# SwiGLU down-projections in seven block products instead of eight, with the sums of weight blocks made on GpSimd

## The chip, the cores and the metric

The kernel runs on one core of a Trainium2 chip. The metric is the device time of one execution in microseconds, and the time of a kernel is the median over its runs.

## The reference

Two transformer blocks of two layers each are run on 512 tokens of width 1024, all in float32. The change touches the feed-forward part of the two layers of the second block:

```python
D_FF_2 = -(-8 * D_MODEL // (3 * 256)) * 256        # 2816

def swiglu(h, w_in, w_out):
    gu = h @ w_in                                    # 512x1024 @ 1024x5632
    return (jax.nn.silu(gu[..., :D_FF_2]) * gu[..., D_FF_2:]) @ w_out   # 512x2816 @ 2816x1024

def second_block(x, ...):
    for i in range(DEPTH):                           # DEPTH = 2
        h = rmsnorm(x, norm_mix[i])
        ...                                          # forgetting attention, then retention
        h = rmsnorm(x, norm_ffn[i])
        x = x + swiglu(h, ffn_w_in[i], ffn_w_out[i])
    return rmsnorm(x, final_norm)
```

## The kernel before, in words

Each engine has its own program, a long list of instructions in a fixed order, and the engines meet only at semaphores. SP issues the loads, ACT and GpSimd (POOL) prepare weights, PE multiplies, and DVE and ACT take results out of the PSUM banks.

**High and low parts.** A product of two float32 matrices is made of three matmuls: each operand is split into a rounded high part and a low part (the rest), and high x high, high x low and low x high are added in PSUM. So a weight tile lands in `w_raw`, ACT copies it to `w_hi` (`act_split`, L1723, which rounds), and GpSimd subtracts to get `w_lo` in four quarters of 128x512 (`split_low`, L693).

**Units and slots.** The weights come in units of 1 MB (128 partitions x 2048 values), which alternate between two slots of `w_raw`, `w_hi` and `w_lo`. The load of a unit waits until GpSimd is through with the unit two before it. ACT's copy of a unit waits until PE has finished the unit two before it. GpSimd's quarters wait for ACT's copy. PE waits for the last quarter (`pe_weights`).

**SwiGLU.** The 2816 hidden features are worked through in 11 groups of 256. A group g has a gate unit g (two blocks of 24 matmuls, banks 0 and 1), an up unit u (two blocks of 24, banks 2 and 3) and a down unit d. PE's order is gate(g), up(g), down(g-1), then the next group. ACT applies silu to the gate blocks, DVE multiplies by the up blocks (`prod`, L2687), ACT makes the high part of the product (`act_hi`, L2056) and DVE the low part (`act_lo`, L2690). The down step multiplies the group's 512 tokens x 256 features by 256x1024 of `w_out`, in 8 blocks of 128 tokens x 512 columns: 6 matmuls each (two chunks of 128 features times three), one bank each out of banks 4 to 7 in turn (`pe_tokens`, L735 to L737). DVE adds each block to the residual `x` (L2269). A block waits until DVE has emptied its bank, which is the block four earlier:

```python
for n in range(KC):                                  # KC = 8
    if n >= 4 or gs[0]:
        pe.wait_ge(*m.upto(f"{t}_acc", along(i, [KC * g + n - 3 for g in gs])))
    pe_tokens(m, b[4 + n % 4][:, :], ..., 2, n // 2, 512, 512 * (n % 2)).then_inc(m.sem("blocks_done"), 1)
```

The last two groups, 9 and 10, are done after all gates and ups in an order of their own (`pe_last_groups`), in which the first block of group 10 needs ACT's copy of its weights first and the low quarters later. The SwiGLU stage appears twice, as `sw0` and `sw1`.

Of the kernel before, what the change touches and what calls it, by code (L numbers as in the profile page):

```python
# [25 lines left out]
G2 = FF2 // 256  # L26
RH, RDK, RDV = 4, 256, 512
# [189 lines left out]
def plan():  # L217
# [94 lines left out]
for _n, (_name, _dmas) in enumerate(UNITS):  # L312
# [14 lines left out]
    ("swiglu", ("sw0", "sw1"), {"silu": 2 * G2, "prod": 2 * G2, "a_hi": 2 * G2, "a_lo": 2 * G2, "acc": KC * (G2 - 1)}),  # L327
# [36 lines left out]
def memory(nc, ctx, dram):  # L364
# [18 lines left out]
    m.bank = [ctx.enter_context(nc.psum_tensor(f"bank{n}", [P, 512], F32)) for n in range(8)]  # L383
# [36 lines left out]
    m.silu, m.prod = view(0, 1024, 2), view(1024, 1024, 2)  # L420
    m.squares, m.centered = view(4096, D), view(4096 + D, 2 * D, 2)
# [4 lines left out]
    m.rope_cos, m.rope_sin = sb("rope_cos", [P, T]), sb("rope_sin", [P, T])  # L426
# [22 lines left out]
    return m  # L449

# [13 lines left out]
def sp_program(m, sp):  # L464
# [217 lines left out]
def pool_program(m, pool):  # L682
# [18 lines left out]
    rest = NU - first_plain - 1  # L701
    assert rest % 2 == 1
    with pool.Fori(0, rest // 2) as i:
        for e in range(2):
            split_low(i * 2 + (first_plain + 1 + e), (first_plain + 1 + e) % 2, 2048)
    split_low(NU - 1, (NU - 1) % 2, 2048)
# [111 lines left out]
def pe_last_groups(m, pe, t, groups, beside, beside_at):  # L818
# [4 lines left out]
    for which, n in TAIL:  # L823
# [8 lines left out]
        if which == 0 and n < 4:  # L832
# [650 lines left out]

def pe_swiglu(m, pe, t, beside, beside_at=7):
# [11 lines left out]
    def down(gs, i=None):  # L1496
        names = [f"{t}.d{g}" for g in gs]
        at = 2 * (gs[0] % 2)
        pe_weights(m, pe, names, i)
        pe.wait_ge(*m.upto(f"{t}_a_lo", along(i, [2 * g + 2 for g in gs])))  # L1500
        for n in range(KC):
            if n >= 4 or gs[0]:
                pe.wait_ge(*m.upto(f"{t}_acc", along(i, [KC * g + n - 3 for g in gs])))
            pe_tokens(m, b[4 + n % 4][:, :], weight(m, names, 2048, 2),
                      (m.act_hi[:, at:at + 2, :], m.act_lo[:, at:at + 2, :]), 2, n // 2, 512, 512 * (n % 2))\
                .then_inc(m.sem("blocks_done"), 1)

# [3 lines left out]
    for x in "gu":  # L1511
        for j in range(2):
            wide(x, [1], None, j)
    down([0])
    with pe.Fori(0, (G2 - 3) // 2) as i:
        for e in range(2):
            gs = range(2 + e, G2 - 1, 2)
            for x in "gu":
                for j in range(2):
                    wide(x, gs, i, j)  # L1520
            down(range(1 + e, G2 - 2, 2), i)
    for x in "gu":
        for j in range(2):
            wide(x, [G2 - 1], None, j)
# [158 lines left out]
def pe_program(m, pe):  # L1683
# [25 lines left out]
    pe_input(m, pe, "ret", "ret_normed", normed, "sw0_acc", KC * (G2 - 1), "ret.q0", True)  # L1709
# [328 lines left out]
def act_swiglu(m, act, t):  # L2038
    s, b, run = m.sem, m.bank, m.nc.scalar.activation

    def gate(gs, i=None):
        if gs[0]:
# [907 lines left out]
```

## Time and profile before

| | |
|---|---|
| median of 3 runs (lowest to highest) | 2517.53 us (2517.27 to 2518.1) |
| span of the profiled execution, first to last instruction | 2515.4 us |
| PE busy | 2502.3 us |
| DVE, ACT, POOL busy | 1032.6, 864.1, 1063.1 us |
| DMA engines' mean share | 28% |

The profiled execution is one run of the same program. Its span leaves out what lies ahead of the first and behind the last instruction, 2.1 us against the median. Busy time counts an instruction from its start to its end, also where it stands waiting for a port inside that time.

### The profile page before, as it was taken

What the parts mean: (1) busy time and instruction counts of PE and PEld (TensorE: products, weight loads), DVE (VectorE), ACT (ScalarE), POOL (GpSimd) and SP (SyncE); (2) the same over time, 40 slices, a digit from 0 to 9 for tenths busy, and PEclk for the clock granted to TensorE, in tenths of its full rate; (3) what the DMA queues carried; (4) which work ended last, traced back from release to release, by engine and by line L of the source; (5) the groups of instructions that cost most, each with busy time, mean ns of one, the idle gap of its engine ahead of it and who ended that gap; (6) DMA issues with size and microseconds to landing.
All of it is one profiled execution on the core that took longest, in us unless ns stands there. A gap on an engine that the chain in (4) does not pass through costs nothing.

```text
span 2515.4 us, 32263 instructions
## 1 busy us (share of the span) xinstructions
PE 2502.3 (99%) x12209; PEld 2081.9 (83%) x12209; DVE 1032.6 (41%) x1829; ACT 864.1 (34%) x1244; POOL 1063.1 (42%) x825
## 2 busy tenths in 40 slices
PE   9999999999999999999999999999999999999998
PEld 8778888888888888888888888888888888888887
DVE  6656434466586444445234222223224133322223
ACT  4544222244565222235324222223232223322222
POOL 4224444444334444444333444444444443444443
PEclk9999999999999999999999999999999999999999
DMA  6113332222222332233221322323322322233322
GB/s 185 59 51 105 100 100 90 94 97 90 83 68 84 101 100 92 91 101 91 77 67 51 130 89 100 100 95 114 101 70 82 101 67 84 92 101 100 99 86 82
DMA packets 161724, 230.78 MB, mean 92 GB/s; under 512 B 10966, under 2 KB 127836, under 8 KB 161500
## 3 DMA queue, kind: packets, MB, share of 16 engines
q1 hardware_dynamic: 161628, 229.43, 28.0%
q8 instruction: 68, 1.11, 0.2%
q14 instruction: 28, 0.23, 0.0%
HBM read 227.32 MB, written 2.10 MB: 91 GB/s over the span
## 4 chain that ended last, share of the span: by engine, by line
PE 51%; issue 30%; POOL 18%; DMA 0%; POOLq 0%; DVE 0%; ACT 0%; SPq 0%
POOL w_lo L693 18%; PE bank L724 8%; PE bank L725 8%; PE bank L726 8%; PE bank L735 4%; PE bank L736 4%; PE bank L737 4%; PE bank L1568 2%; PE bank L1567 2%; PE bank L1569 2%; PE bank L1580 1%; PE bank L774 1%; PE bank L1025 1%; PE bank L979 1%; PE bank L892 0%
## 5 line engine op out<-in xcount | busy, mean ns | idle before, releaser
L693 POOL TENSOR_TENSOR w_lo<-w_raw,w_hi 128x512 fp32r<-128x512 f32 (+1 forms) x820 | 1061.6, 1327 | 1432.0 <-ACT w_hi L1723 1422.4
L1723 ACT ACTIVATE w_hi<-w_raw 128x2048 fp32r<-128x2048 f32 x204 | 390.3, 1913 | 622.1 <-PE bank L737 390.7
L724 PE MATMUL bank<-h_hi,w_hi 128*128 128x512 f32 x1448 | 567.0, 392 | 0.0
L726 PE MATMUL bank<-h_hi,w_lo 128*128 128x512 f32 x1448 | 563.5, 389 | 0.0
L725 PE MATMUL bank<-h_lo,w_hi 128*128 128x512 f32 x1448 | 563.4, 389 | 0.0
L2269 DVE TENSOR_TENSOR x_residual<-x_residual,bank 128x512 f32<-128x512 f32 x455 | 310.9, 687 | 315.8 <-PE bank L737 269.1
L735 PE MATMUL bank<-w_hi,act_hi 128*128 128x512 f32 x952 | 371.0, 390 | 0.0
L737 PE MATMUL bank<-w_hi,act_lo 128*128 128x512 f32 x952 | 370.4, 389 | 0.0
L736 PE MATMUL bank<-w_lo,act_hi 128*128 128x512 f32 x952 | 370.4, 389 | 0.0
L724 PEld LDWEIGHTS bank<-h_hi,w_hi 128*128 128x128 f32 x1448 | 271.8, 188 | 60.8 <-issue 4.2
L725 PEld LDWEIGHTS bank<-h_lo,w_hi 128*128 128x128 f32 x1448 | 271.9, 188 | 56.8 <-issue 1.2
L726 PEld LDWEIGHTS bank<-h_hi,w_lo 128*128 128x128 f32 x1448 | 271.8, 188 | 56.9
L737 PEld LDWEIGHTS bank<-w_hi,act_lo 128*128 128x128 f32 x952 | 178.7, 188 | 37.3
L736 PEld LDWEIGHTS bank<-w_lo,act_hi 128*128 128x128 f32 x952 | 178.7, 188 | 37.0
L735 PEld LDWEIGHTS bank<-w_hi,act_hi 128*128 128x128 f32 x952 | 178.7, 188 | 36.8
L2687 DVE TENSOR_TENSOR work<-bank,work 128x512 f32<-128x512 f32 x44 | 30.4, 692 | 392.8 <-PE bank L726 392.8
L2648 DVE TENSOR_TENSOR work<-work 128x512 f32<-128x512 f32 x64 | 68.6, 1071 | 255.8 <-ACT work L2016 255.8
L2016 ACT ACTIVATE work<-bank 128x512 f32<-128x512 f32 x64 | 38.3, 598 | 227.9 <-PE bank L726 221.1
L1567 PE MATMUL bank<-w_hi,h_hi 128*128 128x512 f32 x256 | 99.9, 390 | 0.0
L1569 PE MATMUL bank<-w_hi,h_lo 128*128 128x512 f32 x256 | 99.6, 389 | 0.0
L1568 PE MATMUL bank<-w_lo,h_hi 128*128 128x512 f32 x256 | 99.6, 389 | 0.0
L2056 ACT ACTIVATE act_hi<-work 128x512 fp32r<-128x512 f32 x44 | 27.8, 632 | 180.5 <-DVE work L2687 180.5
(288 smaller groups left out, 3021.3 us busy)
## 6 DMA issues: line engine op xcount, KB each, us to landing
w_raw<-in_ffn_w_in SPq DMA_DIRECT2D x44, 1024.0 KB, 5.1
w_raw<-in_ffn_w_up SPq DMA_DIRECT2D x32, 1024.0 KB, 5.4
w_raw<-in_ffn_w_down SPq DMA_DIRECT2D x32, 1024.0 KB, 4.8
w_raw<-in_ret_w_in SPq DMA_DIRECT2D x24, 1024.0 KB, 5.1
w_raw<-in_ffn_w_out SPq DMA_DIRECT2D x22, 1024.0 KB, 4.8
w_raw<-in_diff_w_qkv SPq DMA_DIRECT2D x12, 1024.0 KB, 5.2
w_raw<-in_fox_w_in SPq DMA_DIRECT2D x12, 1024.0 KB, 5.3
w_raw<-in_ret_w_out SPq DMA_DIRECT2D x8, 1024.0 KB, 5.0
```

The costliest lines, as they stand in the source:

```text
L693: nc.gpsimd.tensor_tensor(m.w_lo[:, sl, at], m.w_raw[:, sl, at], m.w_hi[:, sl, at].bitcast(F32), ALU.subtract)\
L724: mm(out, hi, x[0][:, k, :], start=k == 0, stop=False)
L725: mm(out, hi, x[1][:, k, :], start=False, stop=False)
L726: last = mm(out, lo, x[0][:, k, :], start=False, stop=k == kc - 1)
L735: mm(out, hi, w[0][:, k, c0:c0 + n], start=begin and k == 0, stop=False)
L736: mm(out, hi, w[1][:, k, c0:c0 + n], start=False, stop=False)
L737: last = mm(out, lo, w[0][:, k, c0:c0 + n], start=False, stop=end and k == kc - 1)
L1567: mm(out, hi, w[0][:, k, :], start=part == 0 and k == 0, stop=False)
L1568: mm(out, hi, w[1][:, k, :], start=False, stop=False)
L1569: last = mm(out, lo, w[0][:, k, :], start=False, stop=part == 1 and k == 3)
L1723: m.nc.scalar.activation(m.w_hi[:, sl, 0:width], m.w_raw[:, sl, 0:width], ACT.Copy).then_inc(m.sem("w_hi_ready"), 1)
L2269: v.tensor_tensor(x, x, bank[:, :], ALU.add).then_inc(s(f"{t}_acc"), 1)
```

## The change

In groups 0 to 8 of each SwiGLU the down step is done with Strassen's seven products. The 512x256 activations are cut into four blocks of 256 tokens x 128 features, the 256x1024 weights into four of 128x512, and the result into four quadrants of 256 tokens x 512 columns. Each product is one 256x128 times 128x512: two token tiles of three matmuls, 42 matmuls for the seven where there were 48.

Five of the products need a sum or a difference of two weight blocks, and five one of two activation blocks. GpSimd makes the five weight sums from `w_raw` (`blocks_low`); ACT rounds them (`weight_mixes_high`); DVE makes the low parts of three of them (`weight_mixes_low`), and GpSimd those of two and of two raw blocks. DVE makes the five activation sums (`mixes`), ACT their high part (`mixes_high`), DVE their low part (`mixes_low`). A product fills two neighbouring banks, 4 and 5 or 6 and 7, in turn. DVE adds both in one instruction of 128x1024 into a running sum per product (five sums, and two quadrants of `x` directly). Behind group 8, `fold` adds the five sums into `x` with ten instructions of 128x1024. The load of such a down unit is two DMAs of 512 KB.

```diff
+PRODUCT_ORDER = (DIFF_3, DIFF_4, SUM_2, SUM_5, SUM_AB, INTO_22, INTO_11)
...
+    def blocks_low(t, gs, i=None):
+        names = [f"{t}.d{g}" for g in gs]
+        sl = slot(names)
+        pool.wait_ge(*m.upto(f"w_landed{sl}", along(i, [LANDED[INDEX[n]] for n in names])))
+        raw = m.w_raw[:, sl, 0:2048].rearrange("p (a b) -> p a b", a=4)
+        for e, out in enumerate((m.mix_dd[:, 0:512], m.mix_dd[:, 512:1024])):
+            nc.gpsimd.tensor_tensor(out, raw[:, 2 * e, :], raw[:, 2 * e + 1, :], ALU.subtract).then_inc(s(f"{t}_w_mixed"), 1)
+        nc.gpsimd.tensor_tensor(m.mix_f, raw[:, 2, :], raw[:, 1, :], ALU.add).then_inc(s(f"{t}_w_mixed"), 1)
+        for e in range(2):
+            nc.gpsimd.tensor_tensor(m.mix_e[:, e, :], raw[:, 2 + e, :], raw[:, e, :], ALU.add).then_inc(s(f"{t}_w_mixed"), 1)
+        for e, (lo, hi) in enumerate(((m.r_lo[:, 1536:2048], m.r_hi[:, 1536:2048]), (m.w_lo[:, sl, 0:512], m.w_hi[:, sl, 0:512]))):
+            pool.wait_ge(*m.upto(f"{t}_w_mix_hi", along(i, [3 * g + 2 + e for g in gs])))
+            nc.gpsimd.tensor_tensor(lo, m.mix_e[:, e, :], hi.bitcast(F32), ALU.subtract).then_inc(s("w_lo_ready"), 1)
+        pool.wait_ge(*m.upto("w_hi_ready", along(i, [INDEX[n] for n in names])))
+        for at in (slice(1024, 1536), slice(512, 1024)):
+            nc.gpsimd.tensor_tensor(m.w_lo[:, sl, at], m.w_raw[:, sl, at], m.w_hi[:, sl, at].bitcast(F32), ALU.subtract)\
+                .then_inc(s("w_lo_ready"), 1)
...
+def pe_products(m, pe, t, gs, i=None):
...
+    pe_weights(m, pe, names, i)
+    pe.wait_ge(*m.upto(f"{t}_w_mix_lo", along(i, [g + 1 for g in gs])))
+    pe.wait_ge(*m.upto(f"{t}_a_lo", along(i, [2 * g + 2 for g in gs])))
+    for n, product in enumerate(PRODUCT_ORDER):
+        x, w = operands[product]
+        if n >= 2 or gs[0]:
+            pe.wait_ge(*m.upto(f"{t}_evicted", along(i, [PRODUCTS * g + n - 1 for g in gs])))
+        for tile in range(2):
+            out, (hi, lo) = m.bank[4 + 2 * ((gs[0] + n) % 2) + tile], (a[:, P * tile:P * tile + P] for a in x)
+            mm(out, hi, w[0], start=True, stop=False)
+            mm(out, hi, w[1], start=False, stop=False)
+            last = mm(out, lo, w[0], start=False, stop=True)
+        last.then_inc(s("blocks_done"), 1)
...
     def gate(gs, i=None):
+        before = [g - 1 for g in gs]
         if gs[0]:
             act_split(m, act, after([f"{t}.g{g}" for g in gs]), i)
+            if before[0] < NS:
+                mixes_high(before, i)
         for j in range(2):
...
             run(m.silu[:, j, :], b[j][:, :], ACT.Silu).then_inc(s(f"{t}_silu"), 1)
+            if j == 0 and gs[0] and before[0] < NS:
+                weight_mixes_high(before, i)
...
+    def evict(gs, i=None):
...
+            dve.wait_ge(*m.upto("blocks_done", block_done(i, names, n)))
...
+                v.tensor_tensor(out, out, bank, ALU.add).then_inc(s(f"{t}_evicted"), 1)
+
+    def fold():
...
+            v.tensor_tensor(x, x, m.sums[product], ALU.add if sign > 0 else ALU.subtract).then_inc(s(f"{t}_acc"), 1)
+
+    def between(gs, i=None):
+        before = [g - 1 for g in gs]
+        corners_low(before, i), mixes(before, i), mixes_low(before, i), weight_mixes_low(before, i)
+        product(gs, 0, i), product(gs, 1, i)
+        evict(before, i)
...
+    between([NS - 1])
+    between([NS])
+    low(NS, 0), low(NS, 1)
+    fold()
+    for j in range(2):
+        product([NS + 1], j), low(NS + 1, j)
```

Three places show how the instructions stand. The first is GpSimd's program for the SwiGLU units. Before, every unit is a run of four low parts (L693):

```order
L693 TENSOR_TENSOR w_lo<-w_raw,w_hi 128x512 x4
L687 REGISTER_ALU
L693 TENSOR_TENSOR w_lo<-w_raw,w_hi 128x512 x4
L703 REGISTER_ALU
L703 COMPARE_AND_BRANCH
```

Now a down unit is nine instructions (L756 to L765; `tokbuf` and `rope` hold the sums, `split_lo` and `w_lo` low parts), ahead of the gate and the up unit (L735):

```order
L756 TENSOR_TENSOR tokbuf<-w_raw 128x512 x2
L757 TENSOR_TENSOR tokbuf<-w_raw 128x512
L759 TENSOR_TENSOR rope<-w_raw 128x512 x2
L762 TENSOR_TENSOR split_lo<-rope,split_hi 128x512
L762 TENSOR_TENSOR w_lo<-rope,w_hi 128x512
L765 TENSOR_TENSOR w_lo<-w_raw,w_hi 128x512 x2
L735 TENSOR_TENSOR w_lo<-w_raw,w_hi 128x512 x8
```

The four low parts of a down unit became five sums and four low parts, so a group has 17 instructions on GpSimd where it had 12.

The second place is PE inside a down step, with the semaphores waited for. Before, the six matmuls of a block (L735 to L737) begin with a wait for `acc`, DVE's count of blocks added, four blocks back:

```order
L735 MATMUL bank<-w_hi,act_hi 128x512 [waits swiglu_acc]
L736 MATMUL bank<-w_lo,act_hi 128x512
L737 MATMUL bank<-w_hi,act_lo 128x512
L735 MATMUL bank<-w_hi,act_hi 128x512
L736 MATMUL bank<-w_lo,act_hi 128x512
L737 MATMUL bank<-w_hi,act_lo 128x512
```

Now the six of a product (L1596 to L1598) begin with a wait for `evicted`, DVE's count of products taken out, two products back:

```order
L1596 MATMUL banks<-w_hi,act_hi 128x512 [waits swiglu_evicted]
L1597 MATMUL banks<-w_lo,act_hi 128x512
L1598 MATMUL banks<-w_hi,act_lo 128x512
L1596 MATMUL banks<-w_hi,act_hi 128x512
L1597 MATMUL banks<-w_lo,act_hi 128x512
L1598 MATMUL banks<-w_hi,act_lo 128x512
```

The six matmuls and their forms are as they were; a product has two banks where a block had one, so only two products can be in PSUM at a time where four blocks could.

The third place is DVE between the last gate and up of a SwiGLU and its last groups. Before, group 10 has a `prod` and a low part twice, and nothing else stands ahead of them:

```order
L2687 TENSOR_TENSOR work<-bank,work 128x512
L2690 TENSOR_TENSOR act_lo<-work,act_hi 128x512
L2687 TENSOR_TENSOR work<-bank,work 128x512
L2690 TENSOR_TENSOR act_lo<-work,act_hi 128x512
```

Now the low parts of group 9 and the ten folds (L2879) stand ahead of group 10's (L2828 and L2834):

```order
L2834 TENSOR_TENSOR act_lo<-work,act_hi 128x512 x2
L2879 TENSOR_TENSOR x_residual<-x_residual,work 128x2x512 x10
L2828 TENSOR_TENSOR work<-banks,work 128x512
L2834 TENSOR_TENSOR act_lo<-work,act_hi 128x512
L2828 TENSOR_TENSOR work<-banks,work 128x512
L2834 TENSOR_TENSOR act_lo<-work,act_hi 128x512
```

So ten instructions of 128x1024 with both inputs in SBUF stand on DVE ahead of the products that ACT and PE wait for.

## Rows read from the trace of the kernel before

**Rows 1.** The page: span, and busy time of the engines.
```profile
span 2515.4 us, 32263 instructions
PE 2502.3 (99%) x12209; PEld 2081.9 (83%) x12209; DVE 1032.6 (41%) x1829; ACT 864.1 (34%) x1244; POOL 1063.1 (42%) x825
```

**Rows 2.** Windows, one group of sw0: us, busy (instructions) by engine, clock, DMA.
```profile
1522.36:1554.98 32.62, 32.62 (x145) 27.03 (x144) 8.40 (x12) 7.99 (x7) 15.11 (x12) 1.00 0.29 98
```

**Rows 3.** Timeline of PE, down(g-1) and the next gate: start us, duration.
```profile
1522.36 0.39 PE L735 MATMUL bank<-w_hi,act_hi 128*128 128x512 f32 x1
...
1526.21 0.39 PE L737 MATMUL bank<-w_hi,act_lo 128*128 128x512 f32 x1
...
1533.23 0.39 PE L724 MATMUL bank<-h_hi,w_hi 128*128 128x512 f32 x1
```

**Rows 4.** Timeline of DVE in the same stretch.
```profile
1522.73 0.69 DVE L2687 TENSOR_TENSOR work<-bank,work 128x512 f32<-128x512 f32 x1 [2.83 <-PE bank L726]
1524.19 0.69 DVE L2690 TENSOR_TENSOR act_lo<-work,act_hi 128x512 fp32r<-128x512 f32 x1 [0.77 <-ACT act_hi L2056]
...
1526.72 0.69 DVE L2269 TENSOR_TENSOR x_residual<-x_residual,bank 128x512 f32<-128x512 f32 x1 [0.65 <-PE bank L737]
```

**Rows 5.** Timeline of ACT in the same stretch.
```profile
1523.46 0.63 ACT L2056 ACTIVATE act_hi<-work 128x512 fp32r<-128x512 f32 x1 [4.80 <-DVE work L2687]
1523.99 1.90 ACT L1723 ACTIVATE w_hi<-w_raw 128x2048 fp32r<-128x2048 f32 x1
1533.43 1.92 ACT L1723 ACTIVATE w_hi<-w_raw 128x2048 fp32r<-128x2048 f32 x1 [7.54 <-PE bank L737]
```

**Rows 6.** Timeline of POOL in the same stretch.
```profile
1525.97 5.03 POOL L693 TENSOR_TENSOR w_lo<-w_raw,w_hi 128x512 fp32r<-128x512 f32 x4 [6.61 <-ACT w_hi L1723]
1535.43 5.04 POOL L693 TENSOR_TENSOR w_lo<-w_raw,w_hi 128x512 fp32r<-128x512 f32 x4 [4.43 <-ACT w_hi L1723]
```

**Rows 7.** The DVE instructions of one form and two widths (by form): busy us, mean ns.
```profile
L2370 DVE CUSTOM_DVE_ANT_0 work<-bank,consts 128x512 f32<-128x512 f32 x32 | 21.4, 688 | 3.5 <-PE bank L1015 2.3 <-PE bank L1025 1.2
L2370 DVE CUSTOM_DVE_ANT_0 work<-bank,consts 128x256 f32<-128x256 f32 x32 | 12.9, 421 | 1.1
```

**Rows 8.** Timelines of DVE, PEld and PE where PE waits for DVE (ffn0's end).
```profile
532.09 1.67 DVE L2652 TENSOR_TENSOR act_lo<-work,act_hi 128x512 fp32r<-128x512 f32 x1
...
533.81 0.19 PEld L837 LDWEIGHTS bank<-w_hi,act_hi 128*128 128x128 f32 x1 [0.67 <-DVE act_lo L2652]
...
533.18 0.39 PE L737 MATMUL bank<-w_hi,act_lo 128*128 128x512 f32 x1
...
534.15 0.40 PE L838 MATMUL bank<-w_hi,act_lo 128*128 128x512 f32 x1
```

**Rows 9.** Timelines of POOL and DVE, both on two SBUF inputs; last row DVE alone.
```profile
621.00 5.93 POOL L693 TENSOR_TENSOR w_lo<-w_raw,w_hi 128x512 fp32r<-128x512 f32 x4 [10.70 <-ACT w_hi L1723]
...
622.87 1.66 DVE L2427 TENSOR_TENSOR work<-tokbuf 128x512 f32<-128x512 f32 x1
...
1143.01 8.69 POOL L693 TENSOR_TENSOR w_lo<-w_raw,w_hi 128x512 fp32r<-128x512 f32 x4 [0.66 <-ACT w_hi L1723]
...
1146.19 2.13 DVE L2316 SCALAR_TENSOR_TENSOR x_residual<-work,x_columns,tokbuf 128x1024 f32<-128x1024 f32 x1
...
2499.88 1.28 DVE L2291 SCALAR_TENSOR_TENSOR x_residual<-x_residual,x_columns,gain 128x1024 f32<-128x1024 f32 x1
```

**Rows 10.** The one line of POOL that writes plain float32.
```profile
L711 POOL TENSOR_TENSOR x_residual<-x_residual,gain x1: 1269/1269/1269, 2508.6 to 2508.6; 128x512 f32<-128x512 f32 x1
```

**Rows 11.** The page, DMA issues: count, KB each, us from issue to landing.
```profile
w_raw<-in_ffn_w_out SPq DMA_DIRECT2D x22, 1024.0 KB, 4.8
```

**Rows 12.** Timelines of ACT, POOL and PE at group 10 of sw1.
```profile
2486.61 1.92 ACT L1723 ACTIVATE w_hi<-w_raw 128x2048 fp32r<-128x2048 f32 x1 [4.14 <-PE bank L726]
...
2488.60 5.47 POOL L693 TENSOR_TENSOR w_lo<-w_raw,w_hi 128x512 fp32r<-128x512 f32 x4 [5.42 <-ACT w_hi L1723]
...
2491.79 0.39 PE L837 MATMUL bank<-w_hi,act_hi 128*128 128x512 f32 x1
```

More of the change, by code:

```diff
@@ L577, in swiglu, with in_blocks @@
         w_in, w_out = d["ffn_w_in_2"][layer], d["ffn_w_out_2"][layer]
+        def in_blocks(names, first, i=None):
+            load(names, [(raw(names, 1024 * (1 - half), 1024, 2), rows(w_out, first, 2, 512 * half, 512 * half + 512)) for half in (1, 0)], i)
         wide([f"{t}.g0"], w_in, [0])
@@ L708, in pool_program @@
+    plain(first_plain + 1, INDEX["sw0.d0"])
+    swiglu("sw0")
+    plain(INDEX[f"sw0.d{NS}"], INDEX["sw1.d0"])
+    swiglu("sw1")
+    plain(INDEX[f"sw1.d{NS}"], NU)
     last = TT - 1
@@ L831, in pe_last_groups @@
             beside()
-        if which == 0 and n < 4:
+        if groups == G2 and (which, n) == (0, 0):
+            pe.wait_ge(*m.upto(f"{t}_evicted", PRODUCTS * NS))
+        elif groups != G2 and which == 0 and n < 4:
             pe.wait_ge(*m.upto(f"{t}_acc", base + n - 3))
@@ L2062, in act_swiglu @@
     gate([1]), up([1]), down([0])
-    with act.Fori(0, (G2 - 3) // 2) as i:
+    with act.Fori(0, (NS - 3) // 2) as i:
         for e in range(2):
-            gs = range(2 + e, G2 - 1, 2)
-            gate(gs, i), up(gs, i), down(range(1 + e, G2 - 2, 2), i)
-    gate([G2 - 1]), up([G2 - 1])
+            gs = range(2 + e, NS - 1, 2)
+            gate(gs, i), up(gs, i), down([g - 1 for g in gs], i)
+    for g in (NS - 1, NS):
+        gate([g]), up([g]), down([g - 1])
+    gate([NS + 1]), up([NS + 1])
 def act_retention(m, act):
@@ L2133, in act_end @@
 def act_end(m, act):
-    s, run, complete = m.sem, m.nc.scalar.activation, tiles_complete(G2)
+    s, run, complete = m.sem, m.nc.scalar.activation, folded_complete()
     for tile in range(TT - 1):
@@ L2636, in add @@
     def add(n):
-        dve_add_block(m, dve, t, n, m.bank[TAIL_BANK[n]], [f"{t}.d{groups - 1}"], n, None, None, False, sums, KC * (groups - 3) + n + 1)
+        before = len(FOLDS) if groups == G2 else KC * (groups - 3) + n + 1
+        dve_add_block(m, dve, t, n, m.bank[TAIL_BANK[n]], [f"{t}.d{groups - 1}"], n, None, None, False, sums, before)
     return add
@@ L2709, in dve_retention @@
+    product([0], 0), product([0], 1)
+    between([1])
+    with dve.Fori(0, (NS - 3) // 2) as i:
+        for e in range(2):
+            between(range(2 + e, NS - 1, 2), i)
+    between([NS - 1])
+    between([NS])
+    low(NS, 0), low(NS, 1)
+    fold()
+    for j in range(2):
+        product([NS + 1], j), low(NS + 1, j)
+    end(dve_last_groups(m, dve, t, G2, False))
 def dve_retention(m, dve, end):
```

220 lines of the change are left out of this document (154 added, 66 removed).

## The prediction

> **What bounds the kernel now.** The page comes first: PE is busy 2502.3 of 2515.4 us, more than twice any other engine [rows 1]. Busy time of pipelined matmuls can hide waits, so the windows come next: one group of sw0 takes 32.62 us and holds 144 weight loads, one for each matmul, at a granted clock of 1.00, the 2.4 GHz level [rows 2]. Last the timeline of PE: 48 matmuls of a down step lie between 1522.36 and 1533.23, which is 0.2265 us from start to start, and 144 x 0.2265 = 32.62 [rows 3]. (The 0.39 in the rows is how long one is in flight, not what it costs.) So PE waits nowhere in a group, and a matmul is worth 0.2265 us. DVE works 8.4, ACT 8.0 and GpSimd 15.1 us of the 32.6 [rows 2]. An engine so idle does not show by its share when it becomes late; what matters is when in the group it delivers.
>
> **The matmuls removed.** Six fewer per group: 1.36 us, times 18 groups (nine in each of two stages), is 24.5 us. All of it lies on the path.
>
> **Emptying the banks.** Of everything added this is nearest to PE. A product begins when the one two before it has left its banks. Count from a product's start: its last matmul starts after 5 x 0.2265 = 1.13; DVE starts 0.51 after that start (1526.21 to 1526.72 [rows 3, 4]). DVE's instruction is 128x1024 with one input from PSUM, which this trace does not have. From 256 to 512 wide a PSUM-fed instruction grows from 421 to 688 ns, 1.04 ns a column [rows 7], so 1024 takes 0.688 + 0.534 = 1.22; the bounds are 1.07 (columns alone) and 1.38 (two of 0.69 [rows 4]). Then PE must wake: DVE ends at 533.76, the weight load starts at 533.81, and the second matmul at 534.15 puts the first, 0.2265 earlier, at 533.92, so 0.16 after DVE [rows 8]. Sum: 1.13 + 0.51 + 1.22 + 0.16 = 3.02 us, where two products take 2.72. PE waits 0.30 at the third, fifth and seventh product (the fourth and sixth then find their banks free): 0.90 a group, 16.2 in all; by the bounds 0.15 to 0.46 a wait, 8 to 25 in all. Before, a block waited for the fourth block back and had 2.7 us more.
>
> **The weights of the down step.** Zero is PE's first matmul of gate(g) (1533.23 in the rows). Down(g-1) is due after 96 matmuls, at 21.74. GpSimd's work before that: the four quarters of u(g), five sums, four low parts. One takes 5.04 / 4 = 1.26 alone [rows 6]; writing plain float32, as the sums do, 1.27 [rows 10]. ACT's copy of u(g) starts at 0.20, and GpSimd at 2.20, as now [rows 5, 6]. That alone would be ready: 2.20 + 9 x 1.26 = 13.5, a wait of 0.7 for ACT's rounding of a sum, 4 x 1.26, so 19.3, or 2.4 early.
>
> But now DVE's sums stand beside it, and they read two SBUF inputs. Where both engines do so, they take turns: a DVE instruction of 512 took 1.66 instead of 0.69, and two of them stretched four of GpSimd's from 5.04 to 5.93, 0.45 a turn; of 1024, 2.13 instead of 1.28, and 5.04 became 8.69, 0.91 a turn [rows 4, 6, 9]. In proportion: 0.22 for 256, 1.14 for 1280. Adding from PSUM does not do this: with DVE's adds beside it GpSimd took 5.03 [rows 4, 6].
>
> In order: DVE ends the last emptying at 1.5 (-0.23 + 0.51 + 1.22), makes a corner's low part until 2.2, and then meets GpSimd with the sums of 512, 512 and 256. So u(g) ends at 2.20 + 5.04 + 0.45 + 0.45 + 0.22 = 8.4. The five sums and the turn of 1280 follow, until 8.4 + 6.3 + 1.14 = 15.8. (The down unit has landed: its load goes out once gate(g)'s quarters are done, ahead of zero, and takes 4.8 [rows 11]; two DMAs instead of one cost only issue time there.) The third sum is done at 13.3; ACT rounds three at once, 1536 wide, in 1.48 (between 0.63 for 512 and 1.91 for 2048 [rows 5]), and at 14.9 DVE asks for its low part of 1536. It gets the port when the fifth sum ends, at 15.8, and holds it 1536 x 1.04 = 1.6, until 17.4. GpSimd's next input, another rounded sum, is ready at 16.6, so it waits for the port; four low parts later it is 22.4, and PE starts at 22.6, **0.86 late**, 15.5 us over 18 groups. The bounds are nothing (it is in time) and the rival below; I take the turns as measured. DVE's and ACT's other new instructions end before 18.5 and are hidden by up(g).
>
> The gate unit that follows is not late: its quarters end at 1531.00, 8.64 after the up step's end at 1522.36 [rows 3, 6], and the down step lasts 9.5 + 0.9.
>
> **Both ends of a stage.** In the first group ACT makes a high part, which waits for a product, ahead of its copy of u(1), some 1.35 later than in the others; part of it is made up, because DVE's sums then come before GpSimd: 0.5 a stage, 1.0 in all. At the end, ten folds of 1024 with two SBUF inputs follow evictions and two low parts, from 2.9 after PE's gate(10) starts. Eight meet GpSimd (four quarters of u(10), four of d9) at 2.2 each (8.69 / 4 [rows 9]), two run alone at 1.2: they end at about 22.9. d9's quarters come 0.4 late. Group 10's first product on DVE waits until 22.9 instead of 16.6, and ACT's copy of d10 stands behind it: it starts at 24.2 instead of 21.9. Now that copy starts 5.2 us ahead of PE's first use and the quarters end 7.5 after it starts, with nothing to spare [rows 12]; so about 2.0 more. I take 2.4 a stage, 4.8 in all; nothing if the folds ran at 1.28 each, 3.5 a stage if they all met GpSimd.
>
> **Sum.** -24.5 + 16.2 + 15.5 + 1.0 + 4.8 = +13.0 us. The profiled span of 2515.4 becomes 2528.4; the median of the runs lies 2.1 above that span, so the median becomes **2530.5 us**, 0.5% slower.
>
> **Rivals.**
> *GpSimd in time.* If the turns cost GpSimd under half of what they did elsewhere, down(g-1) finds its weights ready, and 15.5 + 1.0 fall away: 2514.0. For it: the lateness is the end of a chain of some 22 us, and 4% off it removes it. Against it: each link is a row. With the folds' 4.8 also hidden it is 2509.
>
> *The whole gain.* DVE empties two banks within 0.92 us, or the emptying wakes PE sooner, and nothing is late: 2517.5 - 24.5 = 2493. For it: PE is the only engine near its limit [rows 1]. Against it: columns alone are 1.07.
>
> *A turn costs the whole DVE instruction.* Then the turns are 0.69, 0.69, 0.42 and 1.49 (0.69 + 0.80 for 768 columns more) instead of 0.45, 0.45, 0.22 and 1.14, and the weights come 1.03 later in each group: 18.5 more, 2549. Against it: 0.45 in the rows. It decides from 0.2 us a turn upward.
> The Trainium skill, "SBUF — State Buffer", section "Who interferes with whom", says that whichever of the two engines issues first has the shared ports for its whole instruction and that the other is blocked; by that rule the time would be this rival's 2549. The same section says that a DVE instruction with at most one SBUF input does not contend, and there the trace agrees (5.03 us beside the adds).
>
> **How the numbers follow.** Chances: the forecast 0.54 (its own range 2521 to 2540, from 0.22 to 0.38 a bank wait and a lateness of 0.5 to 1.2), GpSimd in time 0.22, the whole gain 0.10, whole turns 0.14. A measurement of this kernel can tell about 0.2%, 5 us, from no change, so "same" is 2512.5 to 2522.5. Slower: 0.50 of the forecast's 0.54 and 0.14 of whole turns, 0.64. Same: 0.04 and 0.13 of GpSimd in time, 0.17. Faster: 0.09 and 0.10, 0.19. The range of 2511 to 2546 leaves out the whole gain, a little of GpSimd in time and the upper half of whole turns, together 0.2.
>
> **What the profile will show.** In a middle group: gaps of 0.3 us on PE ahead of the third, fifth and seventh product, ended by DVE's emptying, which lasts 1.22. A gap near 0.9 ahead of the first product, ended by GpSimd's last low part. GpSimd's nine instructions of a down unit begin about 8.4 after PE's gate starts, and its first sum takes over 2 us. The period is 33.0 instead of 32.6. At a stage's end folds of 2.1 us and waits of PE at d9 and d10 of 2 to 3 us. The prediction is wrong if PE finds the weights ready (then about 2514 or less), if emptying takes under 1.0, or if GpSimd alone grows beyond 24 us to its last low part.

## The result, and the profile after

The changed kernel takes 2530.6 us (median of 4 runs, 2529.5 to 2532.0), the kernel before 2517.8 beside it: ratio 1.0050, interval 1.0038 to 1.0063. It is slower by 12.8 us, although PE has 108 matmuls less to do. The prediction was 2530.5.

The page of the changed kernel, span and busy time, to be held against [rows 1]:

```profile
span 2529.3 us, 32149 instructions
...
PE 2502.0 (99%) x12101; PEld 2055.1 (81%) x12101; DVE 1258.5 (50%) x1903; ACT 903.5 (36%) x1298; POOL 1238.5 (49%) x915
```

PE's busy time is what it was (2502.3), with 108 instructions fewer: the busy time of pipelined matmuls has hidden the new waits, as foreseen. The window of one group, from its first product to the next group's (columns as in [rows 2]), shows them:

```profile
1559.98:1593.22 33.24, 32.51 (x138) 25.50 (x139) 19.16 (x16) 10.20 (x10) 24.34 (x17) 1.00 0.28 95
```

138 matmuls of 0.2265 us would be 31.26; the group takes 33.24, at a granted clock of 1.00, the 2.4 GHz level. Two us are waits. DVE's work has gone from 8.4 to 19.2 us and GpSimd's from 15.1 to 24.3, both still well under the period. The timeline of PE, where up(g) ends and the products begin, and where the fifth product begins:

```profile
1558.96 0.39 PE L806 MATMUL banks<-h_hi,w_lo 128*128 128x512 f32 x1
1559.98 0.49 PE L1596 MATMUL banks<-split_hi,act_hi 128*128 128x512 f32 x1 [0.64 <-POOL w_lo L765]
...
1560.78 0.40 PE L1596 MATMUL banks<-split_hi,act_hi 128*128 128x512 f32 x1
...
1564.30 0.40 PE L1598 MATMUL banks<-w_hi,act_lo 128*128 128x512 f32 x1
...
1565.68 0.39 PE L1598 MATMUL banks<-w_hi,act_lo 128*128 128x512 f32 x1
1566.10 0.50 PE L1596 MATMUL banks<-split_hi,act_hi 128*128 128x512 f32 x1
...
1566.67 0.40 PE L1598 MATMUL banks<-split_hi,act_lo 128*128 128x512 f32 x1
```

A step is the 0.2265 us from one matmul's start to the next. From 1558.96 to 1560.78 there are four steps, 0.91 without a wait, and 1.82 passed: the down weights are 0.91 us late. From 1565.68, the start of the fourth product's last matmul, to 1566.67 there are three steps, 0.68, and 0.99 passed: 0.31 at the banks, since the fifth product waits until the third (last matmul at 1564.30) is out of its banks. (The bracket's figure for a gap is smaller than the loss, since the matmul before is still in flight for a part of it; losses here are counted from starts.) The timeline of DVE of that group, gate(g) having started at 1537.43:

```profile
1540.06 1.78 DVE L2847 TENSOR_TENSOR tokbuf<-work 128x512 f32<-128x512 f32 x1
1541.76 1.51 DVE L2848 TENSOR_TENSOR tokbuf<-work 128x256 f32<-128x256 f32 x1
...
1552.21 2.56 DVE L2856 TENSOR_TENSOR split_lo<-tokbuf,split_hi 128x1536 fp32r<-128x1536 f32 x1 [5.20 <-ACT split_hi L2154]
...
1564.82 1.22 DVE L2870 TENSOR_TENSOR work<-work,banks 128x1024 f32<-128x1024 f32 x1 [0.48 <-PE banks L1598]
```

And of GpSimd:

```profile
1539.62 6.04 POOL L735 TENSOR_TENSOR w_lo<-w_raw,w_hi 128x512 fp32r<-128x512 f32 x4 [5.07 <-ACT w_hi L1830]
1545.63 3.78 POOL L756 TENSOR_TENSOR tokbuf<-w_raw 128x512 f32<-128x512 f32 x2
...
1553.90 2.03 POOL L762 TENSOR_TENSOR split_lo<-rope,split_hi 128x512 fp32r<-128x512 f32 x1 [0.74 <-ACT split_hi L2156]
...
1557.13 2.52 POOL L765 TENSOR_TENSOR w_lo<-w_raw,w_hi 128x512 fp32r<-128x512 f32 x2
```

The chain can be read off. GpSimd's four quarters of u(g), 5.04 alone [rows 6], take 6.04 beside DVE's sums; its first two sums take 3.78 instead of 2.54 beside DVE's low part of 1280; its first low part of a sum takes 2.03 instead of 1.29 because DVE's 1536 (2.56, of which 1.6 are its own work) holds the port, the access to SBUF at which the two engines wait for each other, until 1554.77. The last low part ends at 1559.65; PE was due at 1559.19.

The chain of waits as totals (releaser, us in total, times, longest), of PE's weight loads and of PE:

```profile
PEld banks L1596 <- DVE work L2870: 22.6, 60, 0.5
PEld banks L1596 <- issue: 12.6, 12, 1.1
...
PEld banks L1596 <- POOL w_lo L765: 5.5, 6, 1.3
```

```profile
PE banks L1596 <- POOL w_lo L765: 10.7, 18, 0.9
PE banks L923 <- POOL w_lo L735: 1.9, 2, 0.9
...
PE banks L919 <- DVE act_lo L2834: 0.7, 2, 0.4
```

The weights are late in all 18 groups, and the last two rows are the waits at the ends of the two stages: one for the last quarters of d10's weights, one for the low part that DVE makes of group 10's product. The row that names "issue", 12 times, looks like nothing: it is the first product of the 12 groups that a loop runs, and it matters below. At the end of sw0 the folds and what stands behind them are, on DVE, ACT and POOL of the changed kernel (timelines; PE's gate(10) starts at 1702.42):

```profile
1704.96 20.20 DVE L2879 TENSOR_TENSOR x_residual<-x_residual,work 128x1024 f32<-128x1024 f32 x10
1725.08 0.68 DVE L2828 TENSOR_TENSOR work<-banks,work 128x512 f32<-128x512 f32 x1
...
1726.33 1.90 ACT L1830 ACTIVATE w_hi<-w_raw 128x2048 fp32r<-128x2048 f32 x1
...
1728.31 5.47 POOL L735 TENSOR_TENSOR w_lo<-w_raw,w_hi 128x512 fp32r<-128x512 f32 x4 [4.23 <-ACT w_hi L1830]
```

And PE there:

```profile
1729.45 0.39 PE L817 MATMUL banks<-w_hi,act_lo 128*128 128x512 f32 x1
1730.21 0.50 PE L919 MATMUL banks<-w_hi,act_hi 128*128 128x512 f32 x1 [0.36 <-DVE act_lo L2834]
...
1732.58 0.50 PE L923 MATMUL banks<-w_lo,act_hi 128*128 128x512 f32 x1 [0.94 <-POOL w_lo L735]
```

The folds end at 1725.16, before GpSimd's quarters of d10 begin. What they delay is group 10's first product on DVE, and behind it ACT's copy of d10, from which those quarters are made.

Counted from the starts of matmuls over both stages, the down weights cost 15.7 us and the stage ends 3.7; the banks cost 16.7, by the experiment that removes them (16.4 counted from starts). With the 24.5 saved that is 11.6 more than before; inside the two stages the traces differ by 12.1, of which 0.5 lies in no single gap. The profiled executions differ by 13.9 in all. Most of the rest is one place ahead of them, in code that the change doesn't touch. These are windows of the same 5 us of the kernel before, of the changed kernel, and of the first experiment:

```profile
1177.00:1182.00 5.00, 5.00 (x44) 5.00 (x44) 2.16 (x4) 0.62 (x2) 3.54 (x3) 1.00 0.06 4
```

```profile
1177.00:1182.00 5.00, 5.00 (x35) 5.00 (x35) 2.16 (x4) 0.00 (x0) 3.83 (x4) 0.74 0.00 0
```

```profile
1177.00:1182.00 5.00, 5.00 (x32) 5.00 (x33) 2.15 (x4) 0.00 (x0) 3.90 (x4) 0.69 0.00 0
```

The granted clock fell to the lower level, 1.2 GHz, for part of this stretch in two of the three executions; PE was busy throughout. It costs some 1.5 us, in work that is the same in all three; why it fell is open. The medians, which lie 12.8 apart, are the better measure of the change.

### The profile page after: what moved, and what is told of

The parts are those of the page before. It is cut to its first block, busy times and chain, and to the rows that moved or that the text cites. A ratio compares the mean times of both kernels' runs of the same rounds, so it can differ in the third digit from the quotient of the medians.

```text
span 2529.3 us, 32149 instructions
## 1 busy us (share of the span) xinstructions
PE 2502.0 (99%) x12101; PEld 2055.1 (81%) x12101; DVE 1258.5 (50%) x1903; ACT 903.5 (36%) x1298; POOL 1238.5 (49%) x915
## 4 chain that ended last, share of the span: by engine, by line
issue 50%; POOL 40%; PE 9%; POOLq 0%; ACT 0%; DMA 0%; DVE 0%; SPq 0%
POOL w_lo L735 32%; POOL tokbuf L756 2%; POOL rope L759 2%; POOL w_lo L765 2%; PE banks L804 1%; PE banks L806 1%; PE banks L805 1%; POOL w_lo L762 1%; POOL tokbuf L757 1%; PE banks L1107 1%; PE banks L1061 1%; PE banks L974 1%; POOL split_lo L762 0%; PE banks L1112 0%; PE banks L1596 0%
## 5 line engine op out<-in xcount | busy, mean ns | idle before, releaser
L735 POOL TENSOR_TENSOR w_lo<-w_raw,w_hi 128x512 fp32r<-128x512 f32 (+1 forms) x748 | 1000.9, 1369 | 1257.2 <-ACT w_hi L1830 1247.4
L1830 ACT ACTIVATE w_hi<-w_raw 128x2048 fp32r<-128x2048 f32 (+1 forms) x186 | 356.0, 1914 | 623.1 <-PE banks L817 254.3
L804 PE MATMUL banks<-h_hi,w_hi 128*128 128x512 f32 x1448 | 567.1, 392 | 0.0
L806 PE MATMUL banks<-h_hi,w_lo 128*128 128x512 f32 x1448 | 563.5, 389 | 0.0
L805 PE MATMUL banks<-h_lo,w_hi 128*128 128x512 f32 x1448 | 563.5, 389 | 0.0
L804 PEld LDWEIGHTS banks<-h_hi,w_hi 128*128 128x128 f32 x1448 | 271.8, 188 | 60.9 <-issue 4.2
L805 PEld LDWEIGHTS banks<-h_lo,w_hi 128*128 128x128 f32 x1448 | 271.8, 188 | 57.1 <-issue 1.2
L806 PEld LDWEIGHTS banks<-h_hi,w_lo 128*128 128x128 f32 x1448 | 271.8, 188 | 56.8
L815 PE MATMUL banks<-w_hi,act_hi 128*128 128x512 f32 x664 | 259.0, 390 | 0.0
L817 PE MATMUL banks<-w_hi,act_lo 128*128 128x512 f32 x664 | 258.4, 389 | 0.0
L816 PE MATMUL banks<-w_lo,act_hi 128*128 128x512 f32 x664 | 258.3, 389 | 0.0
```

Source lines behind the costliest of these rows:

```text
L735: nc.gpsimd.tensor_tensor(m.w_lo[:, sl, at], m.w_raw[:, sl, at], m.w_hi[:, sl, at].bitcast(F32), ALU.subtract)\
L804: mm(out, hi, x[0][:, k, :], start=k == 0, stop=False)
L805: mm(out, hi, x[1][:, k, :], start=False, stop=False)
L806: last = mm(out, lo, x[0][:, k, :], start=False, stop=k == kc - 1)
L815: mm(out, hi, w[0][:, k, c0:c0 + n], start=begin and k == 0, stop=False)
L816: mm(out, hi, w[1][:, k, c0:c0 + n], start=False, stop=False)
```

## The experiments

All are edits of the changed kernel. Each was compared on the same chip with the kernel before, whose median there was 2517.5 to 2518.6; differences below are against the changed kernel's 2530.6, which was measured beside another set of runs of the kernel before (2517.8), so that one of 1 us or less means little by itself.

| kernel | median us | to before, interval | late weights, banks, stage ends |
|---|---|---|---|
| changed | 2530.6 | 1.0050 (1.0038 to 1.0063) | all there |
| three bank pairs | 2513.2 | 0.9981 (0.9972 to 0.9990) | banks gone |
| folds six, two, two | 2529.6 | 1.0047 (1.0033 to 1.0061) | ends a little less |
| no low part of 1536 | 2517.0 | 0.9997 (0.9988 to 1.0006) | lateness gone in 16 of 18 groups |
| raw low parts on DVE | 2516.1 | 0.9990 (0.9981 to 1.0000) | lateness gone |
| loops written out | 2522.4 | 1.0019 (1.0010 to 1.0028) | lateness and banks less |
| folds eight, two | 2527.3 | 1.0035 (1.0021 to 1.0048) | ends gone |
| waits reordered | 2524.9 | 1.0025 (1.0014 to 1.0035) | lateness and banks less |
| combined | 2493.5 | 0.9904 (0.9889 to 0.9920) | all gone |
| combined, written out | 2493.9 | 0.9905 (0.9890 to 0.9920) | all gone |

My theory was the prediction's: three separate costs, the banks, GpSimd's lateness by the port, and the folds' place. The rivals were that a cost lies in the waits as such, or in the engines' sheer work, and would stay or move.

**Three bank pairs.** The products take turns over three pairs; the third is the one that up(g) has left.

```diff
-        if n >= 2 or gs[0]:
-            pe.wait_ge(*m.upto(f"{t}_evicted", along(i, [PRODUCTS * g + n - 1 for g in gs])))
+        if n >= 3 or gs[0]:
+            pe.wait_ge(*m.upto(f"{t}_evicted", along(i, [PRODUCTS * g + max(n - 2, 0) for g in gs])))
+        if n == 2:
+            pe.wait_ge(*m.upto(f"{t}_prod", along(i, [2 * g + 4 for g in gs])))
...
-            out, (hi, lo) = m.bank[4 + 2 * ((gs[0] + n) % 2) + tile], ...
+            out, (hi, lo) = m.bank[PAIR[n % 3] + tile], ...
...
```

> The products use three pairs of banks in turn (the third pair is the one that up(g) has left) and wait for the product three back. Theory (PE waits for banks to be emptied, 15.2 us in all, because only two pairs take turns): three products take 3 x 1.36 = 4.08 us, one plus its emptying 3.02, so the gaps ahead of the third, fifth and seventh product go, and the time falls by 14 to 15 us to about 2516; down's weights stay about 0.9 us late in a group. DVE empties at 1.22 us each under products of 1.36, so it keeps up. Rival (the waits come from DVE being the slower of the two, or from the cost of a wait as such, not from the number of banks): the gaps stay or only move to the next group's start, 2525 to 2531.

Measured 2513.2, 17.4 less, which is more than the 14 to 15 expected; the spans, both with the dip of the clock, differ by 16.7. Its timeline of PE over the third product of a group:

```profile
1558.82 0.39 PE L1603 MATMUL banks<-split_hi,act_lo 128*128 128x512 f32 x1
1559.04 0.39 PE L1601 MATMUL banks<-w_hi,act_hi 128*128 128x512 f32 x1
...
1561.54 0.39 PE L1603 MATMUL banks<-w_hi,act_lo 128*128 128x512 f32 x1
1561.76 0.39 PE L1601 MATMUL banks<-split_hi,act_hi 128*128 128x512 f32 x1
```

The step into a product is 0.22 like any other, at the third (1559.04) and at the fifth (1561.76). The first product is as late as it was (15.8 us over the 18 groups). DVE was never too slow for the products; two pairs were too few.

**The wide low part left out.** This leaves out DVE's low part of three weight sums in all groups but a stage's first, whose values the others use.

```diff
     def weight_mixes_low(gs, i):
+        if gs[0]:
+            return
...
```

> DVE's low part of the three weight sums (1536 wide) is left out in all groups but the first of each stage, whose values the others then use: the output is not the reference's. Theory (GpSimd has time enough for its 13 instructions, and is late because DVE's wide instruction holds the port until 17.4 us of the group): GpSimd's last low part ends about 1.6 us earlier, before PE asks for it, the 0.9 us gap ahead of the first product goes in 16 of 18 groups, and the time falls by 14 us to about 2517; the gaps at the banks stay. Rival (GpSimd simply has too much to do, with the turns against the sums): the gap stays at 0.6 or more, 2526 to 2531.

Measured 2517.0, 13.6 less: the first product is late in the first group of each stage alone (2.3 us for the two; all 18 groups cost 15.7 before), and the banks cost what they did. Timelines of POOL and PE:

```profile
1549.64 1.30 POOL L762 TENSOR_TENSOR split_lo<-rope,split_hi 128x512 fp32r<-128x512 f32 x1 [0.74 <-ACT split_hi L2157]
...
1552.15 2.54 POOL L765 TENSOR_TENSOR w_lo<-w_raw,w_hi 128x512 fp32r<-128x512 f32 x2
```

```profile
1554.69 0.39 PE L806 MATMUL banks<-h_hi,w_lo 128*128 128x512 f32 x1
1554.92 0.40 PE L1597 MATMUL banks<-split_hi,act_hi 128*128 128x512 f32 x1
```

GpSimd isn't short of time, it is held: by 0.73 us (2.03 against 1.30). The 1.6 expected was wrong, the length of DVE's hold rather than the part of it in which GpSimd had something to do. GpSimd ends at 1554.69, 0.23 before PE is due: the chain had no more than that to spare even so.

**The raw blocks' low parts on DVE.** One DVE instruction of 1024 for two of GpSimd of 512.

```diff
-        pool.wait_ge(*m.upto("w_hi_ready", along(i, [INDEX[n] for n in names])))
-        for at in (slice(1024, 1536), slice(512, 1024)):
-            nc.gpsimd.tensor_tensor(m.w_lo[:, sl, at], m.w_raw[:, sl, at], ...
...
+    def raw_low(gs, i):
+        names = [f"{t}.d{g}" for g in gs]
+        at = (slice(None), slot(names), slice(512, 1536))
+        dve.wait_ge(*m.upto("w_hi_ready", along(i, [INDEX[n] for n in names])))
+        v.tensor_tensor(m.w_lo[at], m.w_raw[at], m.w_hi[at].bitcast(F32), ALU.subtract)...
...
```

> The low parts of the two blocks that are no sums are made by one DVE instruction, 1024 wide, in place of two of GpSimd, 512 wide. Theory (the chain of GpSimd's instructions is what makes the weights late, each 1.26 us; a DVE instruction beside it costs it a turn of 0.9 at most): GpSimd is done 2.5 us earlier less up to 0.9, DVE's new instruction ends near 21 us of the group, before 21.7, so the gap ahead of the first product falls from 0.9 to 0.2 or less: 2515 to 2518. Rival (each instruction moved to DVE costs as much in turns as it saves): gap near 0.9, 2530 or more.

Measured 2516.1, 14.5 less; the first product is late in no group (0.00 in all 18). Its timeline of POOL and of DVE:

```profile
1550.40 2.37 POOL L762 TENSOR_TENSOR w_lo<-rope,w_hi 128x512 fp32r<-128x512 f32 x1
```

```profile
1550.39 1.23 DVE L2859 TENSOR_TENSOR w_lo<-w_raw,w_hi 128x1024 fp32r<-128x1024 f32 x1 [1.10 <-ACT w_hi L2163]
```

The move takes 2.52 us from GpSimd and gives 1.08 back, since GpSimd now waits beside DVE's new instruction (2.37 for 1.29). So GpSimd ends 1.4 earlier: at 1552.77, 0.93 before PE is due, where it was 0.46 after.

**The folds' place, two ways.** First six folds where ten stood, and two behind each half of group 10's first products; then eight and two, with none behind the second half.

```diff
...
-    fold()
+    fold(0, 6)
     for j in range(2):
         product([NS + 1], j), low(NS + 1, j)
+        fold(*((6, 8), (8, 10))[j])
```

> The ten folds at a stage's end are spread: six where all ten stood, two after each half of group 10's first products on DVE. Theory (the folds in one piece hold up group 10's first product, by it ACT's copy of d10, and so PE by 1.9 us a stage): DVE reaches group 10's first product about 8 us earlier, the 0.64 and 1.22 us waits at d10 mostly go, and the time falls by about 3.5 us to 2527. Rival (the waits at d10 come from GpSimd's share of the work and not from the folds' place): 2530.6, no change.

Measured 2529.6, 1.0 less, and the two intervals overlap; in the trace the two stage ends cost 3.2 us instead of 3.7. A miss. Group 10's first product on DVE did come 6.1 us earlier, and ACT's copy of d10 1.9, but GpSimd's quarters of d10 ended no sooner. Timelines of DVE and POOL:

```profile
1727.88 4.52 DVE L2880 TENSOR_TENSOR x_residual<-x_residual,work 128x1024 f32<-128x1024 f32 x2
```

```profile
1726.12 7.42 POOL L735 TENSOR_TENSOR w_lo<-w_raw,w_hi 128x512 fp32r<-128x512 f32 x4 [5.30 <-ACT w_hi L1830]
```

The last two folds now met these very quarters, 7.42 us for 5.47: what the earlier copy had gained, a new collision took back. Hence the second version:

```diff
...
-    fold()
+    fold(0, 8)
     for j in range(2):
         product([NS + 1], j), low(NS + 1, j)
+        fold(*((8, 10), (10, 10))[j])
```

> The folds of a stage's end in two pieces: eight where all ten stood, two behind group 10's first product, none behind its second. With the last four behind the products two of them met GpSimd's quarters of d10 (2.3 us each, and the quarters 2.3 instead of 1.3), and only 1.0 of 3.7 us came back. Theory (what makes d10 late is folds that run while GpSimd makes d10's quarters, and ACT's copy ahead of them): here no fold meets those quarters, the copy starts near 22.3 us after group 9's last matmul begins and the quarters end near 30, so about 3 us of 3.7 come back: 2527.5. Rival (the copy, 0.4 us later than before, is late by itself): 2529 to 2530.

Measured 2527.3, 3.3 less; the gaps at d10 are gone from the trace (0.08 us a stage are left). ACT's copy starts 1.9 earlier, as in the first version (22.0 after the start of gate(10), as in the kernel before, where the changed kernel has 23.9), and GpSimd's quarters follow it without a fold beside them. Timelines of ACT and POOL, gate(10) having started at 1702.39:

```profile
1724.41 1.92 ACT L1830 ACTIVATE w_hi<-w_raw 128x2048 fp32r<-128x2048 f32 x1 [2.47 <-PE banks L806]
```

```profile
1726.40 5.47 POOL L735 TENSOR_TENSOR w_lo<-w_raw,w_hi 128x512 fp32r<-128x512 f32 x4 [3.33 <-ACT w_hi L1830]
```

**The loops written out.** In the changed kernel the groups that a loop runs lost more than the few that are written out, at the same places. So all were written out:

```diff
-    with pe.Fori(0, (NS - 3) // 2) as i:
-        for e in range(2):
-            gs = range(2 + e, NS - 1, 2)
-            gate_and_up(gs, i)
-            pe_products(m, pe, t, [g - 1 for g in gs], i)
+    for g in range(2, NS - 1):
+        gate_and_up([g])
+        pe_products(m, pe, t, [g - 1])
```

(and the same on SP, POOL, ACT and DVE).

> The loops over the groups of a SwiGLU stage are written out on all engines, so that no wait there is for a value from a register. In the changed kernel the waits of PE at the banks are 0.28 to 0.33 us in groups that a loop runs and 0.20 to 0.23 in the groups written out, and the first product is 0.9 late in the former and 0.55 to 0.65 in the latter. Theory (a wait with a register's value costs about 0.1 us more each time when it is the last thing that PE waits for): 12 loop groups x (3 x 0.1 + 0.3) = 7 us less, 2523 to 2524. Rival (the last groups differ for another reason, the form of a wait costs nothing): 2529 to 2531.

Measured 2522.4, 8.2 less. What a wait in a loop costs can be split by reading, for each group, when GpSimd's last low part ends, when PE's first product starts (its fourth matmul less three steps), and how long after the start of a product's last matmul DVE begins to empty it:

```
us                                  GpSimd late   PE after GpSimd   product late   DVE after last matmul
changed, 12 groups in loops         0.39 to 0.50  0.44 to 0.45      0.84 to 0.94   0.51 to 0.53
changed, 4 written out              0.38 to 0.47  0.18              0.56 to 0.65   0.43 to 0.44
written out, the same 16 groups     0.39          0.18              0.57           0.43 to 0.44
waits reordered, 12 in loops        0.38 to 0.41  0.17 to 0.19      0.56 to 0.59   0.42 to 0.44
waits reordered, 4 written out      0.38 to 0.47  0.23 to 0.24      0.63 to 0.71   0.50 to 0.51
```

(A stage's first group stands apart: there GpSimd is 0.96 late.) GpSimd comes at nearly the same time either way. The loss is in the waking, the time from the end of what an engine waits for to its own start: 0.27 more on PE, 0.09 on DVE. (What DVE waits for is the product's last matmul; the profile only models a matmul's end, so its start is taken.)

**The waits reordered.** Ahead of the first product PE stands at four waits, and the one that ends last, for GpSimd, comes first in the program; DVE has one more wait behind the one for PE. If each wait behind it costs 0.09, three make 0.27 and one 0.09. Then the order alone should do what writing out did:

```diff
-    pe_weights(m, pe, names, i)
     pe.wait_ge(*m.upto(f"{t}_w_mix_lo", along(i, [g + 1 for g in gs])))
     pe.wait_ge(*m.upto(f"{t}_a_lo", along(i, [2 * g + 2 for g in gs])))
+    if gs[0]:
+        pe.wait_ge(*m.upto(f"{t}_evicted", along(i, [PRODUCTS * g - 1 for g in gs])))
+    pe_weights(m, pe, names, i)
...
-            dve.wait_ge(*m.upto("blocks_done", block_done(i, names, n)))
             if gs[0]:
                 dve.wait_ge(*m.upto(f"{t}_evicted", along(i, [PRODUCTS * (g - 1) + n + 1 for g in gs])))
+            dve.wait_ge(*m.upto("blocks_done", block_done(i, names, n)))
```

> The loops stay; only the order of waits changes: on PE the wait for the down weights is the last of the four ahead of the first product instead of the first, and on DVE the wait for a product's matmuls comes behind, not ahead of, the one for the last round's emptying. The trace of the changed kernel: in loop groups PE starts 0.44 us after GpSimd's last low part, in written-out groups 0.18, and DVE starts an emptying 0.52 after a product's last matmul starts, written out 0.43. Theory (each wait with a register's value that stands behind the wait that ends last costs 0.09 us, three on PE, one on DVE; one that stands ahead of it is hidden): 0.27 + 3 x 0.09 = 0.54 us in each of 12 loop groups, 6.5 us less, about 2524. Rival (what the written-out kernel saved is the loop's branches and the register arithmetic as a whole, wherever the waits stand): 2529 to 2531.

Measured 2524.9, 5.7 less: the loops stay, and their groups now wake as written-out ones do, by the table. Its timelines of PE, POOL and DVE; the first product is 0.58 us late instead of 0.91 (four steps from 1556.81 to 1558.30), GpSimd having ended at 1557.44, and DVE begins to empty the third product 0.42 after its last matmul's start, where it was 0.52 (1564.30 to 1564.82 above):

```profile
1556.81 0.39 PE L806 MATMUL banks<-h_hi,w_lo 128*128 128x512 f32 x1
1557.50 0.50 PE L1598 MATMUL banks<-split_hi,act_hi 128*128 128x512 f32 x1 [0.30 <-POOL w_lo L765]
...
1558.30 0.40 PE L1598 MATMUL banks<-split_hi,act_hi 128*128 128x512 f32 x1
...
1561.73 0.39 PE L1600 MATMUL banks<-w_hi,act_lo 128*128 128x512 f32 x1
```

```profile
1554.92 2.52 POOL L765 TENSOR_TENSOR w_lo<-w_raw,w_hi 128x512 fp32r<-128x512 f32 x2
```

```profile
1562.15 1.22 DVE L2872 TENSOR_TENSOR work<-work,banks 128x1024 f32<-128x1024 f32 x1 [0.39 <-PE banks L1600]
```

By the starts of matmuls the 12 loop groups gained 7.5 us. The six written-out groups (the four of the table and the first of each stage) lost 1.2 by it, 0.06 to 0.07 a wait on either engine, which nobody expected. Why the order goes the other way there stays open.

**All of it in one.** Three pairs, raw low parts on DVE, folds eight and two, with the loops, and then without them.

> Three bank pairs, the raw blocks' low parts on DVE, and the folds in two pieces (eight, then two behind group 10's first product), all in one. Theory (the bank waits, the late weights and the folds' place are three separate costs, and nothing else stands in the way of the matmuls saved): 2530.6 - 17.4 - 14.5 - 2 = 2496.7, range 2494 to 2500; 2493 would be the whole 24.5 us. Rival (DVE, with the new instruction and emptying without pauses of PE, becomes late in its turn, since the period is 1.8 us shorter): gaps at the banks or ahead of the first product come back, 2503 or more.

> The combined kernel with the loops over the groups written out as well. Theory (a register's wait costs only where it is the last one, and in the combined kernel PE waits for nothing in a group): within 2 us of the combined kernel. Rival (each wait with a register's value costs, whether or not it is the last): 5 us or more under the combined kernel.

Measured 2493.5 and 2493.9. The combined kernel is 1.0% faster than the kernel before. It came just under the range expected for it (2494 to 2500): the folds alone had brought 3.3 and not the 2 put into that sum. The window of one of its groups:

```profile
1549.60:1580.90 31.30, 31.30 (x139) 25.90 (x139) 20.39 (x16) 10.20 (x10) 22.93 (x15) 1.00 0.30 101
```

31.30 us for 138 steps is 0.2268 each, the step of the kernel before but for the rounding of the window's ends; PE waits nowhere in a group, and DVE, with more work than ever (20.4), keeps up. And as PE waits for nothing there, writing the loops out gains nothing (inside the two stages both traces are 24.5 us shorter than that of the kernel before): a wait that was over before PE came to it costs PE nothing that the time shows, with or without a register.

## Why the prediction was right

**The matmuls removed** (24.5): in the combined kernel, with every wait gone, the median is 24.0 below that of the kernel before, and inside the two stages the trace is 24.5 shorter.

**Emptying the banks** (16.2 predicted): 16.7 measured, by the three pairs. All three links were right in a loop group: DVE began 0.52 after the last matmul's start (0.51), took 1.22 (1.22) and PE followed after 0.18 (0.16). What I didn't know is that the row for the first link [rows 3, 4] came from a loop, and that 0.09 of it was the wait behind the wait: the kernel before has 0.42 to 0.43 in the groups that it runs outside its loops, as in the first group of sw0, of which these are rows of PE and DVE. In the changed kernel's written-out groups a wait at the banks is 0.20 to 0.26, not 0.30.

```profile
1428.29 0.39 PE L737 MATMUL bank<-w_hi,act_lo 128*128 128x512 f32 x1
```

```profile
1428.71 0.69 DVE L2269 TENSOR_TENSOR x_residual<-x_residual,bank 128x512 f32<-128x512 f32 x1 [0.67 <-PE bank L737]
```

**The weights of the down step** (15.5, and 1.0 for the first groups): 15.7 in all. In a loop group 0.91, where 0.86 was predicted; the two parts erred against each other. GpSimd ended 0.46 late, not 0.66: its quarters of u(g) ended 8.2 after gate(g) began and not 8.4, and DVE's 1536 left the port at 17.3, not 17.4. GpSimd's waits beside DVE were near the forecast as well, 1.00 for the three sums (1.12 predicted) and 1.24 for the 1280 (1.14). PE woke 0.45 after it and not 0.2, by the three waits behind. So the size rests partly on an offset between two small errors, and the 4 written-out groups (0.56 to 0.65) and the first groups (1.14, 0.5 more on GpSimd's side as forecast, with a quick waking) show it. The mechanism is shown from both sides: take away DVE's hold, or GpSimd's last two instructions, and PE finds the weights ready.

**Both ends of a stage** (4.8): 3.7 measured, 1.9 a stage, as waits of 0.64 for DVE's low part of group 10 and 1.22 for d10's last quarters. After gate(10) begins, the folds end at 22.7 (22.9 predicted), ACT's copy of d10 starts at 23.9 (24.2), and the quarters end 7.5 later (7.5). What was too much is the 0.4 for d9, at which PE doesn't wait. The mechanism was right: with ACT's copy back at 22.0 and no fold beside the quarters, the gaps go (folds eight and two). What the first try overlooked is that folds moved behind group 10's products meet GpSimd's quarters of d10, which they don't in the changed kernel, so both have to hold: the copy early, and the folds apart from the quarters.

**The sum**: 13.0 predicted, 12.1 found inside the stages, 12.8 between the medians. That 2530.5 met 2530.6 so closely is luck: the terms together were 1.4 too high (the weights by 0.8, the stage ends by 1.1, the banks 0.5 too low), and 0.5 inside the stages that lies in no single gap and 0.7 between the medians outside them, which no term holds, made most of it up.

**The rivals.** GpSimd in time would have been 2514.0; the two kernels in which it is (the first in 16 of 18 groups) give 2517.0 and 2516.1. The whole gain was priced at 2493, and the combined kernel has 2493.5: the price was right and the conditions, banks emptied and weights made in time, had to be made first. Whole turns are out: u(g)'s quarters would have taken up to 5.04 + 0.69 + 0.69 + 0.42 = 6.84, and took 6.04.
The Trainium skill, "SBUF — State Buffer", section "SBUF: two separate sides", says of a DVE instruction with two SBUF inputs and a GpSimd one that reads SBUF that whichever starts first has the shared ports for its whole instruction, and that the other blocks. (The section that the prediction names has these words for another kind of DVE instruction.) The trace agrees that the engines wait for one another's end: DVE's 1536 begins at 1552.21, but its 1.6 us of work fit only between 1553.16, when GpSimd's sum ends, and its own end at 1554.77; GpSimd's low part, begun at 1553.90, takes 2.03 for 1.29. But the three sums of DVE cost GpSimd's quarters 1.00 together, where their own durations are 1.80, and the instruction of 1024 that was moved to DVE cost GpSimd 1.08, where it takes 1.23. The measurement decides: less than the whole instruction.

## What to carry to other kernels

An algorithm that saves work on the engine at the limit pays only what the engines beside it can deliver in time, and their busy share (19 and 24 of 33 us here) doesn't tell: follow each chain to when it delivers, and count from matmul starts, not from busy time. A loss of 36 us against the gain of 24.5 stood in three places, each removed by a small edit once it was named: one more pair of banks, one instruction moved to the engine that had the time, and folds placed so that they neither hold up the copy of the next weights nor meet the work that follows it. When an instruction is moved, look at what it meets next.

## What was not expected of the hardware

In a loop, a wait that stands behind the one that ends last cost 0.09 us here on DVE, and three of them 0.27 on PE, although what they wait for had long come; put ahead of it they cost nothing that shows (0.17 to 0.19 against 0.18 written out). The profile shows it badly: the waits are listed as "issue", or charged to the engine waited for. With the late wait first, the written-out groups woke as fast (0.18) as the reordered loops; with it last they took 0.24. No run tells what it is in a loop that makes a wait dear.
